# Eight-core decoder trunk: another division of the RG stage's small operations, and another order of the first loads

### What does this kernel compute?

```python
h = h + 0.5 * swiglu_ffn(rmsnorm(h, g1), w_in, w_out)   # 1024 -> 2*2816 -> 1024
# RG-LRU mixer, u = rmsnorm(h, mix_norm)
y = u @ w_in + b_in
gate_branch, xb = split(y);  gate_branch = gelu(gate_branch)
xb = causal_depthwise_conv(xb, conv_w, conv_b)          # 4 taps along the sequence
g = sigmoid(block_diag(xb, gate_w) + gate_b);  gate_x, gate_a = split(g)
log_a = 8 * gate_a * log_sigmoid(lam);  a = exp(log_a)
b = sqrt(-expm1(2 * log_a)) * (gate_x * xb)
h_t = a_t * h_{t-1} + b_t                               # scan along the sequence
h = h + (h_t * gate_branch) @ w_out + b_out
h = h + 0.5 * swiglu_ffn(rmsnorm(h, g2), w_in, w_out)
```

### What does the change do?

Start: the first matrices of the FFNs lie in DRAM by column block, so that one partition's part of a block is 8 KB in one piece where it was 16 pieces of 512 bytes. xT is loaded in eight half blocks, and waits make an order: first block of xT and weights m = 0, then m = 1 to 3, then the rest of xT, then the second matrix. The norms are recorded between the units of the first FFN group. RG stage: the two 3-column history copies of a tile go from DVE to ACT, the decay product from POOL to DVE, the 24 norm squares from POOL to ACT; the gate product stays on POOL. SLACK goes from 0.12 to 0.05 for the whole kernel.

```diff
-SLACK = 0.12
+SLACK = 0.05
...
-        for tb in range(NTB):
-            r = S.HT[:, :, tb * NB:(tb + 1) * NB]
-            DMA("sp", r, xT_v[:, :, tb * NB:(tb + 1) * NB], "x%d" % tb, writes=[r])
+        def load_x(tb, c0, c1):
+            r = S.HT[:, c0:c1, tb * NB:(tb + 1) * NB]
+            return DMA("sp", r, xT_v[:, c0:c1, tb * NB:(tb + 1) * NB], "x%d_%d" % (tb, c0 // 4), writes=[r])
+
+        first_x = [load_x(0, 0, 4), load_x(0, 4, 8)]
...
-                DMA("pool", r, w_in[:, :, :, m, :], "win%d" % s, writes=[r])
+                return DMA("pool", r, w_in[m], "win%d" % s, writes=[r])
...
+            if preload == "x":
+                order = []
+                for m in range(4):
+                    order.append(load_win(m))
+                    if m > 0:
+                        order[m].all.append((first_x + order)[m - 1])
+                gate = order[1:] + [order[3]] * 3
+                for k in range(6):
+                    op = load_x(1 + k // 2, 4 * (k % 2), 4 * (k % 2) + 4)
+                    op.all.append(gate[k])
+                ffn_loads(which, l)[2](after=op)
+            elif preload:
...
+                if preload == "x" and gi == 0:
+                    for fn in deferred[:2]:
+                        fn()
+                    deferred = deferred[2:]
...
                 ACT(rg_xb[c % 2][:, 3:3 + NB], px, AF.Identity, bias=cv("rg_b_in", 8 + ch))
+                ACT(rg_xb[c % 2][:, 0:3], dv("hist", 3 * ch, 3), AF.Copy)
+                ACT(dv("hist", 3 * ch, 3), rg_xb[c % 2][:, NB:NB + 3], AF.Copy)
...
-                CP("dve", XB[:, 0:3], dv("hist", 3 * ch, 3))
...
-                CP("dve", dv("hist", 3 * ch, 3), XB[:, NB:NB + 3])
...
-                TT("pool", u, u, m, ALU.mult)
+                TT("dve", u, u, m, ALU.mult)
...
-                        ones.append(norm_sq1((s_ - 3) // 2, 4 * ((s_ - 3) % 2) + c, "pool"))
+                        ones.append(norm_sq1((s_ - 3) // 2, 4 * ((s_ - 3) % 2) + c, "act"))
...
-        emit_norm(norm_spec(stages[0]))
+        first = norm_spec(stages[0])
         left = []
+        for tb in range(NTB):
+            left += [lambda tb=tb: norm_n1(tb), lambda tb=tb: norm_n2(tb, first)]
...
-                left = emit_ffn("ffn1", 0, tail, deferred=left, at={1: rg_load_in, 4: rg_load_gate})
+                left = emit_ffn("ffn1", 0, tail, deferred=left, preload="x", at={1: rg_load_in, 4: rg_load_gate})
...
+def _blocks(w):
+    w = np.asarray(w, dtype=np.float32).reshape(2, KD, 128, 2, NFF, 128)
+    return np.ascontiguousarray(w.transpose(0, 4, 2, 3, 1, 5))
```

More of the change, by code:

```diff
@@ L410, in build_program @@
     c16_d = dram_in("c16", [128, 512], BF16)
-    ffn_w_in = {"ffn1": dram_in("ffn1_w_in", [2, D, 2 * FF]), "ffn2": dram_in("ffn2_w_in", [2, D, 2 * FF])}
+    ffn_w_in = {w: dram_in(w + "_w_in_m", [2, NFF, 128, 2, KD, 128]) for w in ("ffn1", "ffn2")}
     ffn_w_out = {"ffn1": dram_in("ffn1_w_out", [2, FF, D]), "ffn2": dram_in("ffn2_w_out", [2, FF, D])}
@@ L632, in ffn_loads @@
         def ffn_loads(which, l):
-            w_in = ffn_w_in[which][l].rearrange("(kc p) (two m n) -> p two kc m n", p=128, two=2, m=NFF)
+            w_in = ffn_w_in[which][l]
             w_out = ffn_w_out[which][l].rearrange("(m p) n -> p m n", p=128)
@@ L638, in win, with wout @@
                     r = WIN[m % 4][:, :, :, :]
-                    DMA("pool", r, w_in[:, :, :, m, :], "win%d" % (m % 4), writes=[r])
-            def wout():
+                    DMA("pool", r, w_in[m], "win%d" % (m % 4), writes=[r])
+            def wout(after=None):
                 for m in FGROUPS[0]:
                     r = WOUT[m % 10][:, :]
-                    DMA("pool", r, w_out[:, m, :], "wout%d" % (m % 10), writes=[r])
+                    op = DMA("pool", r, w_out[:, m, :], "wout%d" % (m % 10), writes=[r])
+                    if after is not None:
+                        op.all.append(after)
             return (lambda: win((0, 1))), (lambda: win((2, 3))), wout
         def emit_ffn(which, l, tail=None, between=None, deferred=(), at=None, preload=True):
-            w_in = ffn_w_in[which][l].rearrange("(kc p) (two m n) -> p two kc m n", p=128, two=2, m=NFF)
+            w_in = ffn_w_in[which][l]
             w_out = ffn_w_out[which][l].rearrange("(m p) n -> p m n", p=128)
@@ L660, in emit_ffn @@
             deferred = list(deferred)
-            if preload:
+            if preload == "x":
[10 more added lines that the diff above has]
+            elif preload:
                 for fn in ffn_loads(which, l):
@@ L1382, in run @@
         "cvec": cvec, "rope": rope, "c16": c16,
-        "ffn1_w_in": np.ascontiguousarray(inputs["ffn1_w_in"], dtype=np.float32),
+        "ffn1_w_in_m": _blocks(inputs["ffn1_w_in"]),
         "ffn1_w_out": np.ascontiguousarray(inputs["ffn1_w_out"], dtype=np.float32),
-        "ffn2_w_in": np.ascontiguousarray(inputs["ffn2_w_in"], dtype=np.float32),
+        "ffn2_w_in_m": _blocks(inputs["ffn2_w_in"]),
         "ffn2_w_out": np.ascontiguousarray(inputs["ffn2_w_out"], dtype=np.float32),
```

### What did one profiled run look like?

How to read it: one execution, slowest core, us unless ns; L and a number is a source line. 1 busy time by engine, 2 the same in 40 slices (tenths; PEclk the granted TensorE clock), 3 DMA queues, 4 the chain that set the end, 5 groups by cost and what they waited for, 6 DMA issues and landing times.

```text
span 2893.8 us, 33247 instructions; the slowest of 8 cores (2890.3 to 2893.8 us)
## 1 busy us (share of the span) xinstructions
PE 2689.1 (93%) x13792; PEld 1196.8 (41%) x13792; DVE 1403.6 (49%) x2390; ACT 926.9 (32%) x1742; POOL 419.6 (15%) x564
## 2 busy tenths in 40 slices
PE   3999999878799999999999999799999999999997
PEld 1444444323334433443444344455555444444442
DVE  2233333889963234337323445675566543333346
ACT  3100111577651100123011013268777643001113
POOL 1101000045641000000110000022122111000000
PEclk7999999989899999999999999999999999999998
DMA  8517440300035323431542322511113243233213
GB/s 168 52 18 95 44 44 1 44 0 1 8 40 55 32 27 37 44 30 19 55 51 22 37 37 73 142 41 23 32 28 100 86 48 30 33 44 44 28 17 116
DMA packets 230855, 133.56 MB, mean 46 GB/s; under 512 B 187824, under 2 KB 197296, under 8 KB 230576
## 3 DMA queue, kind: packets, MB, share of 16 engines
q0 software_dynamic: 200192, 82.85, 25.3%
q1 hardware_dynamic: 30512, 48.59, 5.2%
HBM read 189.08 MB, written 16.78 MB: 71 GB/s over the span
## 4 chain that ended last, share of the span: by engine, by line
PE 74%; DVE 18%; ACT 4%; DMA 2%; issue 1%; POOL 1%; SPq 0%; DVEq 0%; POOLq 0%; ACTq 0%
PE ps L485 74%; DVE R L518 9%; DVE R L522 3%; ACT R L501 3%; DMA R<-ffn_w_in 1%; DVE R L833 1%; DVE R L510 1%; POOL R L522 1%; DVE R L513 1%; DVE EC L530 1%; DVE R L530 0%; DVE R L1154 0%; ACT L501 0%; DVE EC L1172 0%; ACT R L1151 0%
## 5 line engine op out<-in xcount | busy, mean ns | idle before, releaser
L485 PE MATMUL ps<-R 128*128 128x512 bf16 (+4 forms) x13440 | 2651.2, 353 | 155.3 <-DVE R L518 47.4
L485 PEld LDWEIGHTS ps<-R 128*128 128x128 bf16 (+1 forms) x13440 | 1172.7, 98 | 1594.6 <-DVE R L518 272.2
L501 ACT ACTIVATE R<-ps 128x512 bf16<-128x512 f32 (+2 forms) x1020 | 529.3, 557 | 1629.6 <-PE ps L485 1554.8
L522 DVE TENSOR_TENSOR R<-R,ps 128x512 bf16<-128x512 f32 x352 | 241.6, 687 | 808.9 <-PE ps L485 680.5
L518 DVE SCALAR_TENSOR_TENSOR R<-ps,R 128x512 f32<-128x512 f32 x672 | 451.4, 690 | 352.5 <-PE ps L485 345.9
L518 DVE SCALAR_TENSOR_TENSOR R<-R,EC 128x512 bf16<-128x512 f32 (+2 forms) x480 | 308.5, 688 | 67.7 <-ACT R L501 65.1
L536 POOL DMA_DIRECT2D R<-ffn_w_in x88 | 109.4, 1255 | 1491.9 <-PE ps L485 1491.0
L501 ACT ACTIVATE R<-R 128x512 bf16<-128x512 f32 (+1 forms) x300 | 174.6, 621 | 165.1 <-DVE R L518 84.3
L522 POOL TENSOR_TENSOR R<-R,EC 128x128 bf16<-128x128 bf16 x256 | 105.3, 431 | 356.3 <-ACT R L501 353.4
L522 DVE TENSOR_TENSOR R<-ps,R 128x512 f32<-128x512 f32 x160 | 104.0, 684 | 86.2 <-PE ps L485 85.8
L522 POOL TENSOR_TENSOR R<-R 128x512 bf16<-128x512 f32 (+1 forms) x88 | 125.6, 1448 | 50.4 <-ACT R L501 35.5
(11 more groups left out here) (31 smaller groups left out, 260.9 us busy)
## 6 DMA issues: line engine op xcount, KB each, us to landing
R<-ffn_w_in POOLq DMA_DIRECT2D x88, 512.0 KB, 8.1
R<-ffn_w_out POOLq DMA_DIRECT2D x88, 256.0 KB, 12.4
R<-xT SPq DMA_DIRECT2D x4, 2048.0 KB, 26.9
h_spill<-R SPq DMA_DIRECT2D x4, 2048.0 KB, 7.7
R<-R SPq DMA_DIRECT2D x256, 32.0 KB, 1.8
R<-h_spill SPq DMA_DIRECT2D x4, 2048.0 KB, 14.4
outT<-R SPq DMA_DIRECT2D x4, 2048.0 KB, 7.5
R<-rg_w_in POOLq DMA_DIRECT2D x2, 2048.0 KB, 28.6
```

The costliest lines, as they stand in the source:

```text
L485: op = P.add("pe", lambda e: e.matmul(out.ap, lhsT.ap, rhs.ap, start=start, stop=stop, skip_group_check=shared), reads=[lhsT, rhs], writes ...
L501: P.add("act", lambda e: e.activation(out.ap, in_.ap, func, bias=_a(bias), scale=_a(scale)), reads=rd, writes=[out], cost=0.08 + 0.00083 * ...
L522: P.add(eng, lambda e: e.tensor_tensor(out.ap, in0.ap, in1.ap, op), reads=[in0, in1], writes=[out], cost=ew(eng, in0))
```

### What were the times without the change?

| | |
|---|---|
| times of three runs | 2895.77, 2921.08, 2987.72 us |
| profiled execution | 2895.36 us, span 2893.8 us, mean granted TensorE clock 0.972 |
| PE, DVE, ACT, POOL busy | 93%, 49%, 32%, 15% of the span |
| chain that ended last | PE 74%, DVE 18%, ACT 4%, DMA 2% |
| POOL products and squares, 128x512 | 88 of 1448 ns |
| DVE scalar_tensor_tensor from SBUF, all 480 | 688 ns |
| DVE tensor_tensor from SBUF, 96 | 709 ns |
| xT, four loads of 2048 KB | 26.9 us from issue to landing |
| first FFN matrix, one column block (1 MB in f32, 512 KB in bf16) | 8.1 us from issue to landing, 1255 ns of POOL to issue |

### Did it help?

Faster: a run takes 2.9% less time than it did.

| | before | changed kernel |
|---|---|---|
| time | 2895.8 and 2921.1 us, the two that count | 2822.4 us, median of four (2821.0 to 2825.5) |
| ratio | | 0.971, 95% interval 0.963 to 0.978 |
| profiled execution, span | 2893.8 us | 2823.9 us |
| PE, DVE, ACT, POOL busy | 93, 49, 32, 15% | 94, 49, 34, 10% |

Some executions of this program, before and after, have one die at a lower clock and are some per cent longer; times given here are medians of the others. In the later series the kernel before took 2894.3 to 2896.8 us, and on one chip 2907.6 to 2910.9, so the gain is 73 us or a little more.

A forecast was written before the change was run, and what follows sets the result against it. The prediction took the start as bound by data arrival, what follows as PE-bound and the RG stage as DVE-limited, with ACT next. 2895 - 32 (start) - 20 (RG stage) = 2843 us; it predicted 2845 us, 2812 to 2882.

The forecast's parts named there:

- within 2%: Whole kernel: the changed kernel's time lies within 2% of the kernel before; chance 0.52.
- faster by over 2%: Whole kernel: the changed kernel is more than 2% faster than the kernel before; chance 0.45.
- little, with no sign known: Whole kernel: the list schedule's smaller slack reorders everything else by little, in an unknown direction; no us in the sum.
- The first FFN matmul: Start: needs 3 MB at 229 GB/s, 13 us, plus about 2 us start and some 9 us norm work: about 24 us.
- The state that stood at 80 us: Start: about 95 matmuls done, the norm's 32 and about 64 of the FFN; should be reached near 48 us.
- all behind is PE-bound and moves forward: After the start: everything later is limited by PE and shifts earlier, minus 32 us.
- DVE limits the stage: RG stage: DVE is busy 56.61 of 60 us, PE has only 45 us of matmuls; the moves save 20 us.
- 32 us of copies away and 22 us of product added: RG stage, DVE: loses two copies of about half a microsecond a tile, gains one product of about 0.69 us, 32 tiles.
- the lengthening by POOL: RG stage: POOL's work lengthens DVE operations; giving half of that back is another 10 to 15 us.
- the 688 ns over the whole kernel: Convolution's DVE operations: whole-kernel mean, held against 974 ns in the RG stage to size POOL's lengthening.
- ACT as the second limit: RG stage: ACT, at 43.19 of 60 us, takes copies and squares, near 30 us, and stops the gain early.
- The feared growth of 35 us: RG stage, strongest opposing case: ACT becomes the limit, holds the convolution's history, start's gain is lost: 2900 us; no separate chance.

### Why was the prediction right in direction and in its range, and which of its terms failed?

The prediction was 2845 us (2812 to 2882), 52 us saved: 32 at the start, 20 in the RG stage, nothing from the slack. Measured were 2822.4 us and 73 us saved. It held "within 2%" to be a little likelier than "faster by over 2%"; the gain was 2.9% by the comparison (interval 2.2 to 3.7).

**The main cause.** Three parts carry the gain, each priced by undoing it alone in the changed kernel: the scheduler's slack 33 us, the moves of small operations in the RG stage 30 us (of these the decay product alone 26), the order of loads and norms at the start 11 us; the weight layout adds 2 us. The sum, 76, is close to the 73 measured. That the forecast of 52 fell into its range is in part luck: a term put at nothing was worth 33 us, and the start was put 10 to 20 us too high.

**The slack: the term that failed most.** The prediction gave it "little, with no sign known". With 0.12 put back alone the kernel took 2855.9 us, and everything behind the RG stage then ran no faster than before. The loss builds up along the whole program: 9 us by the end of the RG stage, 15 at the attention, 28 at the end of its main part, 33 in the last FFN. In the attention's main part the same work took 430 us instead of 417. A constant that reorders all engines in 2800 us of PE-bound work is a term of the size of a whole stage's rework. What in the new order wins the time was not isolated: a granted clock that is a little higher (93 us at its lower level instead of 107) can account for 7 us of it at most, by an estimate at half speed.

**The start: right mechanism, 32 us where it was about 20.** The first FFN matmul was put at 24 us and came at 21.7; the arrival of 3 MB was priced well. The state that stood at 80 us was put at 48 and came at about 52: the 100th weight load moved from 80.0 to 51.6 us. The step that failed is "all behind is PE-bound and moves forward". The gain was 28.9 us at the 64th weight load and 19.0 at the 600th. Recording the norms between the units put the norm's logarithm, its exponential and a 1.28 us table load on ACT between PE and the Silu that frees its bank. PE stood three times (4.1, 3.3 and 3.3 us), and the granted clock was 0.76 from 40 to 60 us and 0.90 from 60 to 80, as it fell to the lower of its two levels around each pause, for 13.7 us in all. With loads and norms in the old order the kernel took 2833.8 us: alone, this part is worth 11 us.

**The RG stage: 20 forecast, 27 measured, but by another sum.** That DVE limits the stage was right: in the changed kernel, in the one before, and with the copies or all three moves put back, the stage is as long as DVE's busy time and 85 to 90 us more. What failed is the pricing of that busy time. The prediction took each operation at its mean duration, 32 us of copies away and 22 us of product added, and gave the lengthening by POOL 10 to 15 us, as a remark made in passing. Its base for that was too low as well: the 688 ns over the whole kernel count 128 short operations of 128x128, and a convolution operation that nothing hinders takes 744 ns.

Two runs show the error. With the decay product alone back on POOL, DVE had 23 us of work less, and yet its busy time grew and the kernel took 26 us longer (2848.2 us). The convolution's operations averaged 1066 ns instead of 844 and the scans 1749 instead of 1420, 31.6 us in all, more than the product's own 23.1; the rest of the 26 us went into longer waits of DVE for PE and ACT. With the history copies alone back on DVE, 28.7 us of busy time in the kernel before, the kernel took only 6 us longer (2828.5): they took 20.8 us, and the convolution and scans 9 us less.

The proof is the kernel with a 512-column product added on POOL that nobody reads, and the order on PE, ACT and DVE untouched: 2846.9 us, 24 more, of which 21 are seen as longer DVE operations. There a convolution operation that began while POOL was idle took 744 ns, and one that began while a POOL operation was under way took 1453 on average and ended 543 to 548 ns after POOL's had, in all 23 cases. So DVE was indeed the busy engine (56.61 of 60 us), but a part of "busy" was time in which it was held up.

The Trainium skill (SBUF — State Buffer, "Who interferes with whom") states this as a rule: a VectorE instruction with two SBUF inputs contends with a GpSimd instruction that reads SBUF, the shared pair of ports is an exclusive lock, and the order of issue decides who blocks. The trace with the added product agrees: operations with two SBUF operands that began behind a POOL operation were held to its end, those that began first were not, and those with one operand in PSUM stayed at 744 ns, against 743 without the added product. Copies and the convolution's first multiplication, with a single operand in SBUF, were held too (542 ns became 917 on average).

**ACT as the second limit.** It was named as what would stop the gain, and as the way to a slower kernel. It took the copies at 195 ns each (12.3 us for 64) and the squares, and was busy for 207.8 of 248 us in the stage. The squares' price cannot be seen, as they were not moved back alone. The feared growth of 35 us did not come.

### What carries over to other kernels?

An engine that is busy for 94% of a stretch need not have that much work: compare the mean duration of its operations with the same shape elsewhere, and if it is longer, look in the timeline for what overlaps it, before taking work off it. Here an elementwise product on POOL cost more DVE time by holding DVE up than it cost when DVE did it itself. And a global constant of the schedule in a diff is a change to every stage; it wants a term of its own and a wide one, not a half sentence.

### What did the runs show that was not expected?

- DVE's history copies of 3 columns before took 154 ns at the least and up to 1244, 475 to 484 on average, while POOL had 146 us of work in the stage. Most of their cost was waiting: those that began with POOL idle took about 160 ns, and those that began while a POOL operation was under way ended 23 to 62 ns after it. This fits with 6 us for their return once POOL had 72 us of work.
- Four 128-column f32 products added on POOL for each tile took 789 ns each on average, where the attention's 128-column bf16 products take 424. What part of the difference is the type, and what part a wait for DVE, was not measured. They cost 26 us, as much as one wide product, but by delaying POOL's own casts and gate products, for which PE waited 29.7 us and DVE 22.0.
- Weights in pieces of 8 KB instead of 512 bytes cut POOL's issue from 1255 to 537 ns and the packets of its queue from 200192 to 31232, and moved the time by 2 us beside the new order of loads, too little to tell from noise.
